# Waits at the stage borders, summation of the context's norms, and idle TensorE products in a two-block transformer kernel

## What was changed

TensorE's wait for `phase_done` goes from the start of eight more stages and of four norms to a later place in them; in its stead TensorE waits for the operands and banks of its first products. The first memory key is projected within the last turn of the stick-breaking heads, and the first gate of each merge turn at the end of the turn before. In `down1`, VectorE takes all four streamed tiles after its first addition, where it took two after each. In the mixed stage the eight chunks of the context are added by VectorE in a tree, and one matmul follows instead of eight, for three of its four sums (the first mean was one matmul already). In six norms of the second block, TensorE issues products of the identity with itself that nobody reads.

```diff
@@ TensorE
+            waiting = [("ln_mixer", 0), ("post_ffn", 0), ("post_mixer", 1), ("post_ffn", 1)]
...
                 for k in range(2):                       # stick
                     project_pair(s, k)
+                    if not s.projects:
+                        memory_key(Step(tally, plan, s.number + 1, 0), k)
...
+            def memory_key(s, u):
+                if u == 0:
+                    pe.wait_ge(*s.before("k_taken"))
+                project(s, u, bank[0][:, u * S:(u + 1) * S], CTX)
...
+            def merge1_middle(s, following):
+                merge1_rest(s)
+                first_gate(following)
...
             def merge2(s):
                 cols = slice(first_column(s.layer), T2)
-                for j in range(2):
-                    pe.wait_ge(*s.before(f"mixed{j}"))
-                    project(s, j, bank[j][:, 0:T2 - cols.start], cols, src=Y2[2])
+                pe.wait_ge(*s.before("mixed0"))
+                pe.wait_ge(*s.done("loaded0"))
+                for c in range(KC):
+                    pe.wait_ge(*s.earlier("conv_done", KC - 1 - c))
+                    m = pe.matmul(bank[0][:, 0:T2 - cols.start], W[0][:, c, :], Y2[2][:, c, cols],
+                                  start=c == 0, stop=c == KC - 1)
+                m.then_inc(*s.tick("unit"))
+                pe.wait_ge(tally.sem("phase_done"), WORKERS * s.number)
+                pe.wait_ge(*s.before("mixed1"))
+                project(s, 1, bank[1][:, 0:T2 - cols.start], cols, src=Y2[2])
...
             def out_tiles(s):
...
+                for c in range(KC):
+                    if c == KC - 1:
+                        pe.wait_ge(*s.earlier("mixed3" if first else "mixed1", 0))
+                    m = pe.matmul(bank[0][:, 0:S], W[0][:, c, :], MX[:, c, cols], start=c == 0, stop=c == KC - 1)
+                m.then_inc(*s.tick("unit"))
+                for u in range(1, 4):
+                    if u == 2:
+                        pe.wait_ge(tally.sem("phase_done"), WORKERS * s.number)
...
+                def tree_mean(k, b, name):               # mix_out
+                    pe.wait_ge(*s.done("paired", k))
+                    pe.matmul(b[:, 0:S], const("mean1024"), tree_sums[:, 0, :], start=True, stop=True)\
+                      .then_inc(*s.tick(name))
...
                 out_tile(1, 2)
-                squares(0, 0)
+                tree_mean(0, bank[5], "variance")
                 out_tile(1, 3)
                 out_tile(1, 4)
-                next_mean(0)
+                tree_mean(1, bank[4], "mean")
                 out_tile(1, 5)
                 out_tile(1, 6)
-                squares(0, 1)
+                tree_mean(2, bank[5], "variance")
...
                 for j in range(2):                       # down
                     pe.wait_ge(*s.before(f"added{j}"))
+                    if j:
+                        pe.wait_ge(tally.sem("phase_done"), WORKERS * s.number)
+                    else:
+                        pe.wait_ge(*s.earlier("hidden0", 0))
                     for q in range(3):
                         u = 3 * j + q
+                        if u == 2:
+                            pe.wait_ge(*s.earlier("hidden1", 0))
...
+            def idle_products(count):
+                for _ in range(count):
+                    pe.matmul(bank[7][:, 0:P], ident, ident, start=True, stop=True)
...
             def layernorm(s):
+                if (kind, s.layer) in waiting:
+                    idle_products(8)
+                    pe.wait_ge(tally.sem("phase_done"), WORKERS * s.number)
...
                 m.then_inc(*s.tick("mean"))
+                idle_products(5 if c0 == 0 else 3)
+                mean_square(s, bank[1][:, 0:T2 - c0], slice(c0, T2), "variance")
+                if (kind, s.layer) != ("post_ffn", LAYERS - 1):
+                    idle_products(8 if c0 == 0 else 5)
...
-                ahead=[("fox_first", 0), ("conv_norm", 0), ("up1", 0), ("attend_first", 0), ("attend_first", 1), ("up2", 0), ("up2", 1)]
-                + follows)
+                ahead=[("fox_first", 0), ("out1", 0), ("down1", 0), ("conv_norm", 0), ("merge2", 0), ("mix_out", 0),
+                       ("conv_norm", 1), ("merge2", 1), ("out2", 1), ("down2", 1), ("up1", 0), ("attend_first", 0), ("attend_first", 1), ("up2", 0), ("up2", 1)]
+                + follows + waiting)
@@ VectorE
                     dve.tensor_tensor(t, t, bank[j][:, 0:S], ALU.add).then_inc(*s.tick(f"added{j}"))   # down1
-                    for k in range(2 * j, 2 * j + 2):
+                    for k in range(4 if j == 0 else 0):
                         ada_tile("down1", s.turn, k)
...
+                def tree(parts):                         # mix_out
+                    link(s, dve.tensor_tensor(tree_sums, parts[:, 0:4, CTX], parts[:, 4:8, CTX], ALU.add))
+                    link(s, dve.tensor_tensor(tree_sums[:, 0:2, :], tree_sums[:, 0:2, :], tree_sums[:, 2:4, :], ALU.add))
+                    dve.tensor_tensor(tree_sums[:, 0, :], tree_sums[:, 0, :], tree_sums[:, 1, :], ALU.add)\
+                       .then_inc(*s.tick("paired"))
...
```

More of the change, by code:

```diff
@@ L477, in program @@
         half_cols = [CTX, XS]
+        tree_sums = work(1024, 4, S)
         half_rstd = [work(2048 + 512 * h, S) for h in range(2)]
@@ L719, in memory @@
                     m.then_inc(*s.tick("logits"))
-                if s.projects:
-                    pe.wait_ge(*s.before("k_taken"))
+                if not s.projects:
+                    first_gate(Step(tally, plan, s.number + 1, 0, counting=False))
+                if s.projects and s.attends:
                     for u in range(2):
-                        project(s, u, bank[0][:, u * S:(u + 1) * S], CTX)
-                        if u == 0 and not s.attends:
-                            ctx_mean(bank[5], ctx_tmp[0], 3)
+                        memory_key(s, u)
                 if s.attends:
@@ L731, in memory @@
                         project(s, 2 + u, bank[1][:, u * S:(u + 1) * S], XS)
-                    if not s.attends:
-                        ctx_mean(bank[6], ctx_tmp[1], 9)
+                        if u == 0 and not s.attends:
+                            ctx_mean(bank[5], ctx_tmp[0], 3)
                 if s.attends:
@@ L753, in memory, with first_gate @@
                         project_tokens(s, 4 + u, [bank[2][:, t * S + u * P:t * S + (u + 1) * P] for t in range(2)], 0)
[L755 to L758, removed]
+                    if not s.attends:
+                        ctx_mean(bank[6], ctx_tmp[1], 9)
+            def first_gate(s):
+                pe.wait_ge(*s.earlier("k_taken", 0))
+                pe.wait_ge(*s.before("gate0"))
+                project(s, 0, bank[0][:, 0:S], XS)
@@ L759, in merge, with merge1_begin, merge1_rest @@
+            def merge1_begin(s):
+                pass
+            def merge1_rest(s):
+                for n in range(4):
+                    if n:
+                        pe.wait_ge(*s.before(f"gate{n}"))
+                        project(s, 2 * n, bank[2 * n][:, 0:S], XS)
                     pe.wait_ge(*s.before(f"mixed{n}"))
-                    project(s, 2 * n + 1, bank[2 * n + 1][:, 0:T2 - cols.start], branches[n][1], src=branches[n][0])
-            def merge1(s):
-                merge(s, [(y, slice(0, S)) for y in Y1], XS, 4)
+                    project(s, 2 * n + 1, bank[2 * n + 1][:, 0:S], CTX, src=Y1[n])
@@ new lines, in out_tiles @@
+            def out_tiles(s):
+                first = s.plan[s.number][0] == "out1"
+                cols = slice(S if first else first_column(s.layer), T2)
+                for name in (("gate0", "mixed0", "gate1", "mixed1") if first else ("mixed0",)):
+                    pe.wait_ge(*s.earlier(name, 0))
+                pe.wait_ge(*s.before("added0"))
+                pe.wait_ge(*s.done("loaded0"))
+                for c in range(KC):
[6 more added lines that the diff above has]
+                        pe.wait_ge(tally.sem("phase_done"), WORKERS * s.number)
@@ L775, in out_tiles @@
                     pe.wait_ge(*s.before(f"added{u}"))
-                    project(s, u, bank[u][:, 0:T2 - cols.start], cols, src=MX)
+                    project(s, u, bank[u][:, 0:S], cols, src=MX)
             def up(s):
@@ L796, in mix_out @@
             def mix_out(s):
-                tile_bank, mean_bank, square_bank = bank[0:4], (bank[4], bank[6]), (bank[5], bank[7])
+                tile_bank, mean_bank = bank[0:4], (bank[4], bank[6])
                 def out_tile(h, i):
@@ L803, in out_tile @@
                     for c in range(KC):
+                        if h + i == 0 and c == KC - 1:
+                            pe.wait_ge(*s.earlier("mixed1", 0))
                         m = pe.matmul(tile_bank[i % 4][:, 0:S], W[i][:, c, :], MX[:, c, half_cols[h]],
@@ L811, in post_mean, with next_mean, squares @@
                               start=True, stop=True).then_inc(*s.tick("mean"))
[L813 removed]
```

(100 more changed lines are left out.)

19 lines of the change are left out of this document (6 added, 13 removed).

## The program it belongs to

```python
# first block, cut to its end
branches = jnp.stack([y_fox, y_lru, y_sb, y_mem], axis=2)
mixed = jnp.sum(sigmoid(gates + b_gate) * einsum('bsnc,ncd->bsnd', branches, w_branch), axis=2)
x = x + mixed @ w_out
h2 = _rms(x, ffn_norm_g)
x = x + (silu(_causal_dwconv(h2 @ w_u[:, :D_FF])) * (h2 @ w_u[:, D_FF:])) @ w_down
# second block, for each of two layers (the context is updated in the first only)
hc = _modulate(xc, mod_c[0], mod_c[1])           # layernorm(xc) * (1 + scale) + shift
yc, mem = _context_mixer(hc, p)                  # attention, linear attention, convolution, merged
xc = _post(xc, yc, mod_c[2], ln1_g, ln1_b)       # layernorm(ALPHA * xc + gate * yc) * g + b
xc = _post(xc, _ffn(_modulate(xc, mod_c[3], mod_c[4]), p), mod_c[5], ln2_g, ln2_b)
x = _post(x, _latent_mixer(_modulate(x, sh1, sc1), mem, cos, sin, p), g1, ln1_g, ln1_b)
x = _post(x, _ffn(_modulate(x, sh2, sc2), p), g2, ln2_g, ln2_b)
```

## The kernel as it stood

| | us |
|---|---|
| time, median of 3 runs | 3212.21 (3208.3 to 3212.28) |
| the profiled execution's own time | 3214.86 |
| its span | 3213.1 |
| TensorE busy | 3066.1 (95%) |
| VectorE busy | 1624.3 (51%) |
| ScalarE busy | 674.1 (21%) |

### Profiler output for the unedited kernel

One profiled execution on the slowest core, in us unless ns is written; L12 is line 12 of the kernel. 1 busy time (PEld: TensorE's weight loads), 2 busy tenths in 40 slices (PEclk: granted clock), 3 DMA queues, 4 the chain that ended last, 5 costly groups with the idle time before them and its releaser, 6 DMA issues. The chain is left out here.

```text
span 3213.1 us, 41219 instructions
## 1 busy us (share of the span) xinstructions
PE 3066.1 (95%) x13794; PEld 2429.4 (76%) x13794; DVE 1624.3 (51%) x3320; ACT 674.1 (21%) x1622; POOL 66.9 (2%) x109
## 2 busy tenths in 40 slices
PE   9999899999998999999999999999989999998998
PEld 8888788878885556667775488888856778887887
DVE  4455226656653357658887244445343565753111
ACT  3334220000003333321112132110043431022001
POOL 0000001100110000000000000000000000000000
PEclk9999899999999999999999999999999999999999
DMA  5243347755761011112221202222211223433443
GB/s 187 93 142 101 125 178 266 265 193 203 255 234 53 2 68 54 61 46 85 85 79 65 90 28 83 89 91 85 85 53 42 69 74 111 150 111 111 150 159 103
DMA packets 104999, 363.21 MB, mean 113 GB/s; under 512 B 11489, under 2 KB 17633, under 8 KB 104801
## 3 DMA queue, kind: packets, MB, share of 16 engines
q1 hardware_dynamic: 90832, 310.92, 28.5%
q0 software_dynamic: 14096, 51.39, 4.5%
HBM read 361.21 MB, written 1.05 MB: 113 GB/s over the span
## 5 line engine op out<-in xcount | busy, mean ns | idle before, releaser
L560 PE MATMUL bank<-H,W 128*128 128x256 f32 (+1 forms) x3616 | 879.8, 401 | 9.2 <-DVEq L305 6.3
L560 PEld LDWEIGHTS bank<-H,W 128*128 128x128 f32 x3616 | 690.8, 192 | 177.9 <-issue 85.9
L560 PE MATMUL bank<-YG,W 128*128 128x256 f32 (+1 forms) x1984 | 525.2, 422 | 7.7 <-ACTq L305 7.5
L560 PEld LDWEIGHTS bank<-YG,W 128*128 128x128 f32 x1984 | 378.0, 191 | 137.6 <-issue 94.4
L1031 PE MATMUL bank<-H,W 128*128 128x512 f32 (+1 forms) x320 | 120.4, 513 | 5.4 <-ACT H L1588 5.4
L1128 PE MATMUL bank<-W,H 128*128 128x256 f32 x512 | 117.1, 379 | 0.0
L1300 ACT ACT_TABLE_LOAD x21 | 26.9, 1283 | 391.3 <-DVEq L305 390.2
L880 PE MATMUL bank<-MX,SQ 128*128 128x256 f32 x480 | 105.2, 379 | 0.0
L1128 PEld LDWEIGHTS bank<-W,H 128*128 128x128 f32 x512 | 94.8, 190 | 13.3 <-issue 1.9
L880 PEld LDWEIGHTS bank<-MX,SQ 128*128 128x128 f32 x480 | 91.2, 190 | 12.4
L1031 PEld LDWEIGHTS bank<-H,W 128*128 128x128 f32 x320 | 60.2, 192 | 49.0 <-issue 43.2
(11 more groups left out here) (425 smaller groups left out, 4316.3 us busy)
## 6 DMA issues: line engine op xcount, KB each, us to landing
W<-stream SPq DMA_DIRECT2D x556, 512.0 KB, 3.3
WORK<-ada POOLq DMA_DIRECT2D x59, 512.0 KB, 4.0
SQ<-ada POOLq DMA_DIRECT2D x28, 512.0 KB, 5.0
W<-stream SPq DMA_DIRECT2D x24, 384.0 KB, 3.2
YG<-ada POOLq DMA_DIRECT2D x9, 512.0 KB, 4.5
W<-stream SPq DMA_DIRECT2D x16, 128.0 KB, 2.4
CN<-consts SPq DMA_DIRECT2D x1, 1984.0 KB, 15.4
X<-x_in SPq DMA_DIRECT2D x2, 512.0 KB, 5.0
```

The source lines that it names most:

```text
L560: m = pe.matmul(out_ap, W[u][:, c, :], src[:, c, cols], start=first and c == 0, stop=last and c == k - 1)
```

## On the chip

Run time went down by 1.5%.

| | before | after |
|---|---|---|
| time, median (lowest to highest), us | 3211.50 (3208.30 to 3212.28) | 3162.47 (3162.11 to 3164.87) |
| the profiled execution's own time, us | 3214.86 | 3162.11 |
| its span, us | 3213.1 | 3160.3 |
| TensorE busy, us | 3066.1 | 3052.0 |
| span less TensorE busy, us | 147.0 | 108.3 |

The kernel became 49.0 us faster: the ratio is 0.9845, 95% interval 0.9832 to 0.9857.

A forecast was written before the change was run, and what follows sets the result against it. The prediction took TensorE to bound the kernel, busy for 3066.1 of 3213.1 us. Gains of 18 + 8 + 6 + 5 = 37 us gave 3175 us, range 3155 to 3198.

The forecast's parts named there:

- Border waits: Stage heads where TensorE waited for every engine: most now wait only for data and bank, 18 of 30.1 us gained.
- Handover from stick-breaking to memory heads: Stretch from 320 to 360 us: projecting the first memory key inside earlier waits should win 8 us.
- The clock: Steadier granted clock at the four stretches, partly by the idle products: about 6 us gained.
- four stretches: Places at 320 to 360, 680, 960 and 2320 us, with TensorE idle and mean clock 0.79 to 0.91.
- Tree sums in the mixed stage: Three sums of eight products become one each, saving 9.5 us; VectorE's longer chain leaves 5 us counted.
- The way to slower: Waits only move (10 us gained), idle products cost 20 us, tree chain stalls 8 us: 3230 us; slower had chance 0.03.

## Afterwards

### Why the prediction was nearly right, and what it sized wrongly

The forecast was 3175 us, range 3155 to 3198, and 3162.47 us was measured: 49.0 us gained where 37 were forecast. The main cause is that TensorE waits less between and within stages and, the larger part, that the same products then run at a higher granted clock. In the traces the span fell by 52.8 us. Of that, **24.9 us are the same products in less time**, 19.4 us are waiting that went (idle products, which nobody reads and which keep TensorE busy, count as waiting), and 8.5 us are products left out. The mean granted clock rose from 0.984 to 0.994; TensorE ran at half clock for 82.6 us of its busy time before and for 31.2 us after, and half the difference, 25.7 us, is an estimate of the clock's part that agrees with the 24.9.

- **Border waits, 18 us forecast.** The forecast held that most projections at a stage's head had waited for ends of stages they did not need, and that VectorE's last two streamed tiles held up the first second-block norm. Both hold. With eight stages waiting for the whole stage before again the kernel took 3176.3 us, 13.9 us more; with the tiles spread as before 3170.5 us, 8.0 us more, and a 3.84 us wait for VectorE came back. Together that is 21.9 us; the two spans are 11.9 and 3.9 us longer, and all but 0.4 us of that is waiting. One premise was too broad: that nearly all of the 147 us that TensorE sat idle lay at stage borders. Three groups of waits inside the attention stages alone had 33.1 us in 34 places (10.5, 10.0 and 12.6 us), and 127.6 us of waiting remain.
- **Handover from stick-breaking to memory heads, 8 us forecast.** The first logits of the memory heads start 7.8 us earlier, with their first key projected within the waits of the last stick-breaking turn. The first gate of the merge, projected ahead in the same manner, was not priced by itself; its place gained 4.6 us more. With both put back the kernel took 3180.6 us, 18.1 us more; of the 17.6 us by which its span is longer, 8.9 us are slower products.
- **The clock, 6 us forecast: this is the step that failed in size.** The forecast priced the clock at four stretches, beside the waits, and took the idle products for a part of it. Instead the same products took 24.9 us less, about what the clock gave back by the estimate above. The four stretches held only 30.0 of the 82.6 us that TensorE was busy at half clock; the rest lay at other places. Two experiments isolate the clock. Without the 85 idle products the kernel took 3168.9 us, 6.4 us more, with 4.5 us more useful time and the same waiting. And with the two advance projections put back, 28 idle products in the two waits that the first of them had filled brought 3180.6 down to 3176.4 us, with 3.5 us less useful time and no less waiting. The Trainium skill, page "TensorE: Matmul & The Clock Gate", section "What's actually happening", says that the array's clock is gated by how busy the engine has lately been. The trace agrees: 0.50 was granted from 335 to 340 us, where TensorE was busy for 2.4 of 5 us, and 1.00 where products filled the same waits.
- **Tree sums in the mixed stage, 5 us forecast.** Summing by eight matmuls again cost 4.9 us, of 8.5 us of removed products. Much of the rest went into a 2.19 us wait for VectorE's tree and a 1.70 us wait ahead of the stage's first `up` tile, as the forecast feared, and into a spell of lower clock. That the 5 us were met so closely is in part luck: the stage itself is 3.0 us longer with the eights, and the interval is about 5 us either way.
- **The way to slower, 85 idle products on the path for 20 us.** It did not come: they take 21.8 us, but inside waits. Without them the waiting was 127.7 us against 127.6 us with them.

The sum came as near as it did by errors that partly cancel: border waits and handover, 26 us forecast, came in the traces with 19.4 us less waiting in all, and the clock made up for it and more.

Undone one at a time, the five parts cost 6.4 + 13.9 + 8.0 + 4.9 + 18.1 = 51.3 us against 49.0 us in all, or 43.0 us when each gain is taken against the kernel before timed beside it. The intervals are about 5 us on either side, so it is not shown that the parts simply add up. The order of the three small ones (tree sums, idle products, tiles) is not settled, and their intervals all touch the changed kernel's, though no execution of them was as fast as the slowest of the changed kernel. Parts of the change that were not undone by themselves are the finer waits of four norms, the first projection ahead of the convolution's norm in layer 1, and a later place of the context's first norm. How the 24.9 us divide is shown for the idle products (4.5) and the two advance projections (8.9). The other 11.5 us stay open: with the eight stages' waits put back the useful time grew by 0.4 us and with the tiles spread as before not at all, and with the eights it grew by 4.8 us more than by its products, but through spells of lower clock in other stages, and that was the slowest of its four executions.

### What to carry to other kernels

Price a wait of a TensorE-bound kernel as the wait and the slower products behind it: compare the duration of the same sum at full clock and with a spell of half clock in it (3.62 and 5.41 us here) before deciding what a border costs. Fill the wait with the next stage's products where banks and operands allow, which moves the work and holds the clock; where they do not, products that nobody reads can pay: the 85 here fitted into the waits and added no waiting in all. When a tree replaces matmuls, compare the other engine's chain with the work left to hide it.

### What the runs showed of the hardware that was not expected

The granted clock fell to 0.50 (1.2 of 2.4 GHz) behind short waits. In the kernel with the two projections put back it was 0.61 to 0.50 from 330 to 345 us, where TensorE was busy for 2.36, 2.36 and 3.09 of each 5 us and its longest wait was 3.47 us. In the kernel without idle products it was 0.57 from 2292 to 2296 us, in the norm at the end of layer 0, behind waits of 1.89 and 1.52 us; the 10 us ahead of these had 1.00.

Where a spell of half clock falls also differs between kernels whose instructions up to that point are the same. The first memory logits of the changed kernel, of the one without idle products and of the one with two streamed tiles after each addition of `down1`:

```profile
362.12 1.99 PE L726 MATMUL bank<-WORK 128*128 128x256 f32 x8 [1.28 <-ACTq L305]
```

```profile
360.62 1.99 PE L726 MATMUL bank<-WORK 128*128 128x256 f32 x8 [1.27 <-ACTq L305]
```

```profile
359.10 1.99 PE L726 MATMUL bank<-WORK 128*128 128x256 f32 x8 [1.27 <-ACTq L305]
```

They spread over 3.0 us; the first kernel has a granted clock of 0.96 from 320 to 360 us, the other two 1.00. A difference of 2 or 3 us at one place of one trace is therefore no proof of a cause; the 3.4 us by which the 28 idle products brought these logits forward are little more, and what supports them is that the four executions with the products (3173.2 to 3177.5 us) are all faster than the four without (3179.7 to 3182.0).
